# A gated-linear-attention layer with a mixture of experts: VectorE's third product ahead of a residual half

## The chip, the cores and the metric

One Trainium2 chip, one NeuronCore. The metric is the device time in microseconds (us) of one execution, as the median of several.

## The reference

One decoder layer on 1024 tokens of width 1024, in float32. Cut to what matters:

```python
u = rms_norm(x, mix_norm)
proj = u @ gla_w_in                      # q, k (4 heads of 128), v, g (4 heads of 192), r, mq
log_decay = log_sigmoid(r @ w_gate_up + b_gate) / 16
# gated linear attention, causal, per head:  S_t = diag(exp(g_t)) S_{t-1} + k_t v_t^T ; o_t = S_t^T q_t
o = rms_norm(o, out_gain) * silu(g)
mem_o = softmax(mq @ mem_k^T / 8) @ mem_v            # 4 heads over 256 memory rows
h = x + concat([o, mem_o]) @ w_out
out = rms_norm(h + moe(rms_norm(h)))     # top-1 group, top-2 of its 4 experts, 16 experts
```

## The kernel before

The kernel has four stages: normalising and projecting the tokens (to about 295 us of the profiled span), the mixing steps (about 300 to 605 us), routing, and the expert products with the final norm.

The change is in the mixing steps. The tokens are in 8 tiles of 128. There are 10 steps, and in step s up to three tiles are in flight: `a` = s does its attention scores, `b` = s - 1 its outputs, its state and its output projection, and `c_` = s - 2 its residual and router. All three are there in six steps, those with `a` from 2 to 7. Each engine has its own instruction stream with an order written out by hand, and semaphores between them; an engine works through its stream in order.

The scores of a tile are made in seven levels (`LEVELS = 7`). Each level has a product on VectorE, `level(a, lvl)`: keys and queries times a decay factor, into one of two buffers `level_op`. GpSimd makes the argument of the factor (`exponent`, lines 719 to 727), ScalarE its exponential (`factor`, lines 871 and 874). TensorE then makes the four heads' scores (`scores(a, lvl)`, line 1577), and VectorE keeps them under a mask (`keep(a, lvl)`, line 1169, with a small memset that carries its waits). "The third level's product" is `level(a, 2)`. Products of level 0 to 5 have line 1154, the last one line 1152.

TensorE's order in a step is `scores(a, 0)`, the router of an older tile, `outputs(b)` (lines 1594 and 1595), one product of the output projection of `c_`, `scores(a, 1)`, `state_products(b)` (line 1604), three products of that projection, `scores(a, 2)`, `memory_logits(a)` (line 1614), two products, `scores(a, 3)`, the turned keys (line 1473), four products, `scores(a, 4)`, two products, and the rest. One product of the projection is two instructions in the profile (line 1686). The projection has 8 products for each half of 512 columns, both halves in the same bank (bank 7), so that the first product of the second half waits until VectorE has added the first half to the residual (`h_added`). The third of the three products before `scores(a, 2)` ends the first half.

VectorE's part of a step begins with `level(a, 1)` and `keep(a, 0)`, then the state update of `b` (line 1220, four instructions, waits for `state_products`), then `add_residual(c_, 0)` (line 1187, waits for the tile of `x` and for the first half of the projection), then `level(a, 2)` and `keep(a, 1)`, the gated outputs of `b` (line 1237, four instructions), `decay_queries(a)` (line 1181), `level(a, 3)`, `keep(a, 2)`, the maxima of the memory logits (line 1247), and `level(a, 4)`. A level's product waits for its factor and until the scores two levels back have left `level_op`:

```python
dve.wait_ge(exp_ready, n + 1)
hold(dve, scores_filled, g - 1)
```

GpSimd makes the argument of a later level when `fac_used` tells that an older factor has been taken, which a product or a decay reports. The tile of `x` for the residual is fetched by SyncE's queue (line 580) once the tile before has left.

Of the kernel before, what the change touches and what calls it, by code (L numbers as in the profile page):

```python
# [55 lines left out]
def hybrid_layer(nc, x, mem, mix_norm, ffn_norm, mem_norm, final_norm, gla_w_in, gla_w_gate_up,  # L56
# [46 lines left out]
    with ExitStack() as ctx:  # L103
# [87 lines left out]
        def heads_of(bank):  # L191
            return psum[bank][:, :].rearrange("p (h t) -> p h t", h=HEADS)

        def cols(bank, n, parts):
            return psum[bank][:, 0:n].rearrange("p (a b) -> p a b", a=parts)
# [136 lines left out]
        def item(t, what):  # L332

            return t * ITEMS + ITEM[what]
# [5 lines left out]
        def level_no(t, lvl):  # L340
            return t * LEVELS + lvl

        def half(lvl):
            return (P // 2) >> lvl
# [102 lines left out]
        def step_last(a):  # L447

            return a is None or a == TILES - 1

        def keys_and_queries(t, s):

            both = blocks[:, t, K_AT:K_AT + 2 * KEY]
            return bass.AP(both.tensor, both.offset, [list(both.ap[0]), [2 * s, KEY // (2 * s)], [KEY + s, 2], [1, s]])
# [12 lines left out]
        def hold(eng, sem, value):  # L467

            if not (isinstance(value, int) and value <= 0):
                eng.wait_ge(sem, value)  # L470
# [567 lines left out]
        def _(dve):  # L1038
# [107 lines left out]
            def level(t, lvl):  # L1146

                g, n, s = level_no(t, lvl), item(t, lvl), half(lvl)
                dve.wait_ge(exp_ready, n + 1)
                hold(dve, scores_filled, g - 1)  # L1150
                if lvl == LEVELS - 1:
                    dve.tensor_tensor(level_op[:, g % 2, :], blocks[:, t, K_AT:K_AT + KEY], fac[:, n % 3, :], ALU.mult).then_inc(fac_used, 1)
                else:
                    dve.tensor_tensor(level_op[:, g % 2, :].rearrange("p (r x s) -> p r x s", x=2, s=s), keys_and_queries(t, s),  # L1154
                                      fac[:, n % 3, :].rearrange("p (r x s) -> p r x s", x=2, s=s), ALU.mult).then_inc(fac_used, 1)

            def keep(t, lvl):


                g, s = level_no(t, lvl), half(lvl)  # L1160
                wait_apart((scores_filled, g + 1), (scores_kept, g), (o_filled, t - 1))
                mask = masks[:, lvl:lvl + 1, :].to_broadcast([P, HEADS, P])
                to = scoresT[:, t % 2, :].rearrange("p (h t) -> p h t", h=HEADS)
                of = heads_of(g % 2)
                if lvl < LEVELS - 1:
                    mask = mask.rearrange("p h (b x s) -> p h b x s", x=2, s=s)[:, :, :, 1, :]
                    to = to.rearrange("p h (b x s) -> p h b x s", x=2, s=s)[:, :, :, 1, :]
                    of = psum[g % 2][:, 0:KEY // 2].rearrange("p (h b s) -> p h b s", h=HEADS, s=s)
                dve.copy_predicated(to, mask, of).then_inc(scores_kept, 1)

            def decay_keys(t):
                n = item(t, "k")
                dve.wait_ge(exp_ready, n + 1)
                hold(dve, kdT_filled, t)
                dve.tensor_tensor(k_decayed[:, :, :], heads_in(t, K_AT), fac[:, n % 3, :].rearrange("p (h t) -> p h t", h=HEADS), ALU.mult).then_inc(fac_used, 1)
# [29 lines left out]
            def mix_dve(a, b, c_):  # L1205
                if a is not None:
                    if a == 0:
                        level(a, 0)
                        decay_keys(a)
                    level(a, 1)  # L1210
                    keep(a, 0)
                    if a >= 3:
                        add_bias(a - 3)
                if b is not None and b < TILES - 1:
                    dve.wait_ge(kv_filled, b + 1)
                    dve.wait_ge(o_filled, b + 1)
                    dve.wait_ge(decay_ready, b + 1)
                    hold(dve, state_done, b)
                    for h in range(HEADS):
                        ins = dve.scalar_tensor_tensor(state[:, h, :], state[:, h, :], decay_all[:, h:h + 1],  # L1220
                                                       cols(4 + h // 2, 2 * DV, 2)[:, h % 2, :], ALU.mult, ALU.add)
                    ins.then_inc(state_done, 1)
                if c_ is not None:
                    add_residual(c_, 0)
                if c_ == TILES - 1:
                    early_low(0, 2)
                    early_low(1, 0)
                    early_low(1, 1)
                if a is not None:
                    level(a, 2)  # L1230
                    keep(a, 1)
                if b is not None:
                    dve.wait_ge(o_rstd_ready, b + 1)
                    gate = blocks[:, b, G_AT:G_AT + MIX]
                    for h in range(HEADS):
                        part = slice(h * DV, (h + 1) * DV)
                        ins = dve.scalar_tensor_tensor(mixed[:, part], cols(2 + h // 2, 2 * DV, 2)[:, h % 2, :], o_rstd[:, h:h + 1],
                                                       gate[:, part], ALU.mult, ALU.mult)
                    ins.then_inc(mix_ready, 1)
                if a is not None:  # L1240
                    decay_queries(a)
                    level(a, 3)
                    keep(a, 2)
                    hold(dve, probs_ready, a)
                    for n in (0, 1):
                        dve.wait_ge(attn_filled, 2 * a + n + 1)
                        ins = dve.tensor_reduce(neg_max[:, 2 * n:2 * n + 2], cols(4 + n, 512, 2), AX.X, ALU.max, negate=True)
                    ins.then_inc(negmax_ready, 1)
                    level(a, 4)
                    keep(a, 3)  # L1250
                    level(a, 5)
                if c_ is not None:
                    add_residual(c_, 1)
                if a is not None:
                    keep(a, 4)
                if b is not None:
                    dve.wait_ge(cat_filled[1], b + 1)
                    hold(dve, proj_filled, 2 * b - 2)
                    dve.tensor_copy(catT[:, b % 2, 4:8, :], heads_of(3)).then_inc(cat_taken[1], 1)  # L1259
                if a is not None:  # L1260
                    level(a, 6)
                if c_ is not None and c_ < TILES - 1:
                    normed_rows(c_)
                if c_ == TILES - 2:
                    early_low(0, 0)
                    early_low(0, 1)
                if a is not None:
                    keep(a, 5)
                    dve.wait_ge(probsT_filled[1], a + 1)
                    hold(dve, mem_filled, a)  # L1270
                    dve.tensor_copy(probsT[:, 2:4, :, :].rearrange("p h m t -> p (h m) t"), heads_of(5)).then_inc(probsT_taken[1], 1)
                if c_ is not None:
                    dve.wait_ge(uT_filled[1], c_ + 1)
                    hold(dve, router_filled, c_)
                    dve.tensor_copy(uT[:, 4:8, :], heads_of(3)).then_inc(uT_taken[1], 1)
                if a is not None:
                    if a + 1 < TILES:
                        level(a + 1, 0)
                    keep(a, 6)
                    if a + 1 < TILES:  # L1280
                        decay_keys(a + 1)
                    hold(dve, mem_taken, a)
                    dve.reciprocal(row_inv, row_sum).then_inc(row_inv_ready, 1)
                    dve.wait_ge(row_inv_ready, a + 1)
                    dve.wait_ge(mem_filled, a + 1)
                    hold(dve, cat_filled[1], a)
                    dve.tensor_tensor(mixed[:, MIX:MIX + MEMW].rearrange("p (e u d) -> p u e d", e=2, u=2),
                                      psum[6][:, 0:MEMW].rearrange("p (u e d) -> p u e d", u=2, e=2),
                                      row_inv.rearrange("p (u e) -> p u e", u=2).unsqueeze(3).to_broadcast([P, 2, 2, MHD]),
                                      ALU.mult).then_inc(mem_taken, 1)  # L1290
                if c_ is not None and step_last(a):
                    add_bias(c_)
# [552 lines left out]
```

## Time and profile before

| | us |
|---|---|
| median of 3 runs | 909.72 |
| lowest, highest | 909.55, 912.21 |
| the profiled execution, its own time | 912.61 |
| span in its profile | 910.6 |
| TensorE matmul busy | 795.3 |
| VectorE busy | 454.2 |
| ScalarE busy | 369.7 |
| GpSimd busy | 212.3 |

PE is TensorE's matmuls, PEld its weight loads, DVE VectorE, ACT ScalarE, POOL GpSimd, SP SyncE. A time in brackets behind an instruction is how long its engine sat idle before it, and what ended that.

### The profile page before, as it was taken

The page shows a single profiled execution, that of the slowest core. Times are in us where ns is not written, and L with a number is a line of the kernel's source. Part 1 is how long each engine was busy: PE and PEld are TensorE (multiplying, and loading weights), DVE is VectorE, ACT ScalarE, POOL GpSimd, SP SyncE. Part 2 cuts the span into 40 slices and gives each one's busy share as a digit, 9 for nine tenths or more (in the row PEclk, how much of TensorE's full clock was granted, in tenths as well). Part 3 has the DMA queues.
Part 4 walks back from the last instruction along what each step waited for, and adds up shares of the span by engine and source line. Part 5 has one row for each costly group of instructions (what it writes and reads, how often), then busy time and mean ns, then how long its engine had stood idle before and what let it go on. Part 6 is the DMA issues. An engine that isn't in the chain of part 4 may idle for free.

```text
span 910.6 us, 13028 instructions
## 1 busy us (share of the span) xinstructions
PE 795.3 (87%) x4078; PEld 650.2 (71%) x4079; DVE 454.2 (50%) x722; ACT 369.7 (41%) x610; POOL 212.3 (23%) x317
## 2 busy tenths in 40 slices
PE   5899999999999679999999999955999999999600
PEld 4798777789999577667667666434888888788500
DVE  5812332321121654544644643475885799664167
ACT  5613355532111462323323322401866688553122
POOL 2430000000000643424424430002321323111085
PEclk9999999999999579999999999966999999999855
DMA  8422111111110700203243224356798699966296
GB/s 309 135 51 59 35 46 47 35 35 53 53 36 1 277 1 1 90 28 116 85 170 116 71 93 162 115 187 222 271 400 329 239 391 404 372 238 221 100 312 260
DMA packets 61196, 140.26 MB, mean 154 GB/s; under 512 B 3744, under 2 KB 23232, under 8 KB 61152
## 3 DMA queue, kind: packets, MB, share of 16 engines
q1 hardware_dynamic: 51024, 104.41, 32.5%
q0 software_dynamic: 6528, 22.16, 7.3%
q10 hardware_dynamic: 3600, 13.11, 3.5%
q8 instruction: 27, 0.44, 0.2%
q14 instruction: 17, 0.14, 0.0%
HBM read 106.11 MB, written 33.55 MB: 153 GB/s over the span
## 4 chain that ended last, share of the span: by engine, by line
PE 73%; DMA 10%; DVE 6%; ACT 3%; POOL 3%; issue 3%; DVEq 0%; SPq 0%; ACTq 0%; POOLq 0%
PE bank L1519 28%; PE bank L1686 12%; PE bank L1779 10%; DMA staging<-in_w_up 6%; PE bank L1473 6%; PE bank L1800 5%; PE bank L1577 5%; PE bank L1666 1%; DMA activations<-y_rows,region_a 1%; DMA region_a<-in_x 1%; POOL activations L781 1%; PE bank L1645 1%; DVE work L1154 1%; PE bank L1614 1%; PE bank L1594 1%
## 5 line engine op out<-in xcount | busy, mean ns | idle before, releaser
L1779 PE MATMUL bank<-weight_parts,rowsT_parts 128*128 (+1 forms) x576 | 143.3, 398 | 3.0 <-DVE work L1432 1.6
L1519 PE MATMUL bank<-weight_pieces,xT_parts 128*128 128x384 f32 (+1 forms) x768 | 136.4, 337 | 0.6 <-DVE xT_parts L1064 0.5
L1519 PEld LDWEIGHTS bank<-weight_pieces,xT_parts 128*128 128x128 f32 x768 | 134.6, 188 | 1.3 <-DVE xT_parts L1064 0.8
L1686 PE MATMUL bank<-weight_ring,region_a 128*128 128x512 f32 x256 | 124.6, 619 | 1.8 <-DVE region_a L1259 1.0
L1779 PEld LDWEIGHTS bank<-weight_parts,rowsT_parts 128*128 128x128 f32 x576 | 107.2, 190 | 26.2 <-issue 2.7
L1519 PE MATMUL bank<-xT_parts,weight_pieces 128*128 128x512 f32 x480 | 111.6, 392 | 0.0
L1399 DVE TENSOR_TENSOR weight_parts<-staging,weight_parts x43 | 98.3, 2286 | 18.5 <-ACT weight_parts L973 17.3
L726 POOL TENSOR_TENSOR work<-activations 128x256 f32<-128x256 f32 x56 | 39.6, 707 | 289.2 <-DVE activations L1077 241.2
L1519 PEld LDWEIGHTS bank<-xT_parts,weight_pieces 128*128 128x128 f32 x480 | 89.4, 188 | 24.3 <-issue 6.1
L1069 DVE TENSOR_TENSOR weight_pieces<-work,weight_pieces 128x1024 fp32r<-128x1024 f32 (+2 forms) x30 | 32.6, 1086 | 124.0 <-ACT weight_pieces L815 123.9
L1577 PEld LDWEIGHTS bank<-work 128*128 128x128 f32 x384 | 55.6, 217 | 42.6 <-DVE work L1154 23.8
L973 ACT ACTIVATE weight_parts<-staging x43 | 82.6, 1920 | 5.9 <-issue 3.5
L1686 PEld LDWEIGHTS bank<-weight_ring,region_a 128*128 128x128 f32 x256 | 46.8, 196 | 43.7 <-issue 42.0
L815 ACT ACTIVATE weight_pieces<-work 128x1024 fp32r<-128x1024 f32 (+2 forms) x30 | 28.5, 949 | 120.5 <-PE bank L1519 120.5
L1577 PE MATMUL bank<-work 128*128 128x64 f32 x384 | 57.0, 299 | 22.8 <-DVE work L1154 22.7
L1800 PE MATMUL bank<-weight_parts,hidT_parts 128*128 (+1 forms) x288 | 71.4, 398 | 2.1 <-DVE hidT_parts L1409 2.0
L1800 PEld LDWEIGHTS bank<-weight_parts,hidT_parts 128*128 128x128 f32 x288 | 54.8, 191 | 14.8 <-DVE hidT_parts L1409 2.3
L760 POOL COPY region_a<-region_a 128x1 int32 (+1 forms) x24 | 24.2, 1008 | 158.6 <-PE bank L1473 158.6
L874 ACT ACTIVATE work<-work 128x512 f32<-128x512 f32 x64 | 38.9, 628 | 44.0 <-POOL work L727 44.0
L1154 DVE TENSOR_TENSOR work<-activations,work 128x512 f32<-128x512 f32 x48 | 34.1, 711 | 34.1 <-ACT work L874 34.1
L663 POOL TENSOR_TENSOR stat<-stat,eps 128x1 f32<-128x1 f32 (+1 forms) x26 | 5.4, 206 | 181.6 <-ACT region_a L886 90.5
L727 POOL TENSOR_TENSOR work<-activations 128x256 f32<-128x256 f32 x56 | 42.3, 755 | 0.0
(229 smaller groups left out, 1061.1 us busy)
## 6 DMA issues: line engine op xcount, KB each, us to landing
staging<-in_w_up SPq DMA_DIRECT2D x28, 1024.0 KB, 10.0
staging<-in_w_down SPq DMA_DIRECT2D x15, 1024.0 KB, 10.3
y_rows<-zeros SPq DMA_DIRECT2D x8, 1024.0 KB, 8.0
y_rows<-region_a ACTq DMA_DIRECT2D x12, 512.0 KB, 7.0
y_rows<-work ACTq DMA_DIRECT2D x12, 512.0 KB, 6.5
work<-in_gla_w_in SPq DMA_DIRECT2D x10, 512.0 KB, 3.7
work<-in_gla_w_in SPq DMA_DIRECT2D x12, 384.0 KB, 3.3
activations<-in_x SPq DMA_DIRECT2D x8, 512.0 KB, 8.3
```

The lines of the kernel that those rows point to most:

```text
L726: pool.tensor_tensor(fh[:, :, 0, :], mid, bh[:, :, 0, :], ALU.subtract)
L727: pool.tensor_tensor(fh[:, :, 1, :], bh[:, :, 1, :], mid, ALU.subtract).then_inc(arg_ready, 1)
L874: act.activation(fac[:, n % 3, :], fac[:, n % 3, :], ACT.Exp, scale=GATE_SCALE).then_inc(exp_ready, 1)
L973: act.activation(slot_of(p, 0, slice(0, PIECE), e), raw_of(p, e), ACT.Copy).then_inc(part_high[p], 1)
L1154: dve.tensor_tensor(level_op[:, g % 2, :].rearrange("p (r x s) -> p r x s", x=2, s=s), keys_and_queries(t, s), fac[:, n % 3, :].rearrange( ...
L1399: dve.tensor_tensor(slot_of(p, 1, share, e), raw_of(p, e), slot_of(p, 0, share, e).bitcast(f32), ALU.subtract).then_inc(part_low[p], 1)
L1473: ins = pe.transpose(dst, src, ident[:, :])
L1519: ins = pe.matmul(o, stationary, moving, start=(k0 + k == 0 and a + c == 0), stop=(k0 + k == KD - 1 and a == 1))
L1577: ins = pe.matmul(to, op[:, h, :], later_half, start=True, stop=True)
L1686: ins = pe.matmul(psum[bank][:, :], catT[:, t % 2, k, :], w_out_half[n][:, k, :], start=(k == 0), stop=(k == KD - 1))
L1779: ins = pe.matmul(psum[2 + 4 * u][:, :], rowsT[u][:, a, p * KD // 2 + k, :], slot_of(p, b, slice(k * 2 * FF, (k + 1) * 2 * FF), e), start= ...
L1800: ins = pe.matmul(psum[4 + n][:, :], hidT[:, u, a, k, :], slot_of(2, b, slice(k * D + n * 512, k * D + n * 512 + 512), e), start=(k == 0 a ...
```

## The change

In a mixing step VectorE issues `level(a, 2)` directly behind the state update of `b`, ahead of `add_residual(c_, 0)`; before, it came behind it. `keep(a, 1)` stays where it was. Nothing is added or removed. Where `c_` is None (the first two steps) or `a` is None (the last two), the order of the instructions is the same as before.

```diff
@@ -1220,6 +1220,8 @@
                         ins = dve.scalar_tensor_tensor(state[:, h, :], state[:, h, :], decay_all[:, h:h + 1],
                                                        cols(4 + h // 2, 2 * DV, 2)[:, h % 2, :], ALU.mult, ALU.add)
                     ins.then_inc(state_done, 1)
+                if a is not None:
+                    level(a, 2)
                 if c_ is not None:
                     add_residual(c_, 0)
                 if c_ == TILES - 1:
@@ -1227,7 +1229,6 @@
                     early_low(1, 0)
                     early_low(1, 1)
                 if a is not None:
-                    level(a, 2)
                     keep(a, 1)
                 if b is not None:
                     dve.wait_ge(o_rstd_ready, b + 1)
```

## Rows read from the trace of the kernel before

**Rows 1.** The page: shares of the chain that ended last, by engine.

```profile
PE 73%; DMA 10%; DVE 6%; ACT 3%; POOL 3%; issue 3%; DVEq 0%; SPq 0%; ACTq 0%; POOLq 0%
```

**Rows 2.** Waits of TensorE, 355 to 560 us: total us, times, longest us.

```profile
PE bank L1577 <- DVE work L1154: 9.1, 6, 1.9
```

**Rows 3.** Timeline of TensorE, step a = 3: start, us, instruction.

```profile
394.86 2.74 PE L1686 MATMUL bank<-weight_ring,region_a 128*128 128x512 f32 x6
399.05 1.11 PE L1577 MATMUL bank<-work 128*128 128x64 f32 x8 [1.45 <-DVE work L1154]
400.08 1.14 PE L1614 MATMUL bank<-mem_kT,mqT 64*128 64x256 f32 x8
401.15 1.98 PE L1686 MATMUL bank<-weight_ring,region_a 128*128 128x512 f32 x4
402.97 1.00 PE L1577 MATMUL bank<-work 128*128 128x64 f32 x8
```

**Rows 4.** Timeline of VectorE, the same step.

```profile
395.06 1.39 DVE L1220 SCALAR_TENSOR_TENSOR work<-work,stat,bank 128x192 f32<-128x192 f32 x4 [5.50 <-PE bank L1604]
397.70 0.69 DVE L1187 TENSOR_TENSOR region_a<-region_a,bank 128x512 f32<-128x512 f32 x1 [1.25 <-PE bank L1686]
398.31 0.68 DVE L1154 TENSOR_TENSOR work<-activations,work 128x512 f32<-128x512 f32 x1
398.92 0.44 DVE L1169 COPY_PREDICATED work<-masks,bank 128x256 f32<-128x256 uint8 x1
...
399.25 1.39 DVE L1237 SCALAR_TENSOR_TENSOR work<-bank,stat,activations 128x192 f32<-128x192 f32 x4
400.56 0.68 DVE L1181 TENSOR_TENSOR work<-activations,work 128x512 f32<-128x512 f32 x1
401.15 0.68 DVE L1154 TENSOR_TENSOR work<-activations,work 128x512 f32<-128x512 f32 x1
...
405.60 0.69 DVE L1154 TENSOR_TENSOR work<-activations,work 128x512 f32<-128x512 f32 x1 [2.21 <-ACT work L874]
```

**Rows 5.** Timeline of ScalarE, the same step.

```profile
387.15 0.63 ACT L874 ACTIVATE work<-work 128x512 f32<-128x512 f32 x1 [1.87 <-POOL work L727]
...
396.06 0.63 ACT L874 ACTIVATE work<-work 128x512 f32<-128x512 f32 x1 [2.09 <-POOL work L727]
```

**Rows 6.** Timeline of GpSimd, the same step.

```profile
395.41 0.61 POOL L727 TENSOR_TENSOR work<-activations 128x256 f32<-128x256 f32 x1
399.07 0.73 POOL L726 TENSOR_TENSOR work<-activations 128x256 f32<-128x256 f32 x1 [3.05 <-DVE work L1154]
...
401.32 0.99 POOL L726 TENSOR_TENSOR work<-activations 128x256 f32<-128x256 f32 x1 [0.94 <-DVE work L1181]
```

**Rows 7.** Timeline of TensorE, step a = 2.

```profile
364.24 1.54 PE L1614 MATMUL bank<-mem_kT,mqT 64*128 64x256 f32 x8
365.70 3.23 PE L1686 MATMUL bank<-weight_ring,region_a 128*128 128x512 f32 x4
368.77 1.00 PE L1577 MATMUL bank<-work 128*128 128x64 f32 x8
```

**Rows 8.** Stretches of steps a = 2 and 3: us, busy PE, PEld, DVE, ACT, POOL, then PEclk.

```profile
365.00:367.00 2.00, 2.00 (x6) 0.84 (x5) 2.00 (x6) 0.00 (x0) 1.53 (x3) 0.50 0.00 0
...
395.00:400.00 5.00, 3.55 (x15) 1.76 (x13) 3.69 (x11) 0.63 (x1) 1.95 (x4) 1.00 0.00 0
```

**Rows 9.** The chain of waits, steps a = 4 and 5: start, us, what.

```profile
433.25 1.11 PE bank L1577 x8
...
453.57 12.94 DMA region_a<-in_x
...
466.53 0.04 DVE region_a L1187
...
467.87 1.11 PE bank L1577 x8
```

**Rows 10.** Timeline of SyncE's queue at the end of mixing.

```profile
601.92 0.70 SPq L608 DMA_DIRECT2D staging<-in_w_down  x1
```

## The prediction

> **What bounds the kernel now.** I read the page's chain first: 73% of what ended last is TensorE and only 6% VectorE [rows 1]. So an edit of VectorE's order pays only where TensorE waits for VectorE. The waits of TensorE over the steps in question say where that is: 9.1 us in six waits, all of one kind, scores behind a level's product [rows 2]. Six is the number of steps in which tiles a, b and c_ are all in flight, and the only steps that the change reorders.
>
> The timeline of TensorE shows the wait. The six projection instructions end at 394.86 + 2.74 = 397.60, and the third level's scores begin at 399.05, after 1.45 us of idleness [rows 3]. VectorE shows why: it is done with the state update at 396.45, sits idle 1.25 us for the projection's first half, adds the residual at 397.70, and only then makes the product, from 398.31 to 398.99 [rows 4]. TensorE starts 0.06 us behind it. The product itself needed nothing from the projection. In all but one of the six steps the wait is 1.45 us; in step a = 5 it is 1.9 us [rows 2], because the residual waits for the tile of x there, whose transfer takes 12.94 us and lands at 466.51 [rows 9].
>
> **The change, part by part.** Nothing is added or removed, and no transfer is moved; one VectorE instruction per step changes place with another. So the sum is made of when things become ready.
>
> *The product at its new place.* Four instructions of the state update's kind are followed by the next 1.31 us after their start (399.25 to 400.56 in rows 4), so the product can start at 395.06 + 1.31 = 396.37 and end at 397.05; TensorE can use it from 397.11. Could its own waits hold it? The factor of level 2 is the ScalarE exponential at 387.15, done at 387.78, 8.6 us before [rows 5]. The buffer is free once level 0's scores are done, before the step's state products. Back to back, TensorE's groups start 0.16 us before the modelled end of the group ahead (401.15 + 1.98 against 402.97 in rows 3), so it asks for these scores at 397.44. The product is 0.33 us early. The stall there goes altogether: 399.05 - 397.44 = 1.61 us, and 0.11 us more since a group of scores behind a stall takes 1.11 us and one without 1.00 us [rows 3]. That is 1.72 us per step if nothing else comes up.
>
> *The residual.* Its release by the projection stays at 397.70, later than the product's end, so it isn't delayed. It ends at 398.39. TensorE needs it for the second half, now at 401.15 - 1.72 = 399.43: a margin of 1.0 us. In step a = 5 the residual ends at about 466.51 + 0.02 + 0.69 = 467.22. TensorE's scores end there now at 467.87 + 1.11, and the logits behind them take about 1.07 us (400.08 to 401.15 in rows 3); less the 2.15 us that this step could win (1.9 + 0.16 + 0.11) it comes to the second half at about 467.9, still behind the residual.
>
> *What is late next.* The fourth level's product. From the residual's start VectorE has today 401.15 + 0.68 - 397.70 = 4.13 us to its end, with one product in between that now lies ahead; the place of a product is 0.61 us (398.31 to 398.92 in rows 4). So it ends at 397.70 + 4.13 - 0.61 = 401.22 and TensorE can begin at 401.28. TensorE, gaining the whole 1.72 us, would ask for it at 402.97 - 1.72 = 401.25. So these scores are met a few hundredths late, and above all too late for their weight load to go ahead: I price them in the stalled form, 401.28 + 1.11 = 402.39 against 402.97 + 1.00 = 403.97 now. **The step gains 1.58 us**, bounded by VectorE from the residual to the fourth product. The fourth factor itself is ready at 396.69 [rows 5].
>
> In step a = 5 the same chain starts from the late residual, at 466.53 [rows 9], and gives 466.53 + 3.58 + 1.11 = 471.22 for the end of the fourth scores. Now, with the distances of rows 3 from the third scores (402.97 + 1.00 - 399.05 = 4.92 us), it is 467.87 + 4.92 = 472.79. That is 1.57 us. Its longer stall isn't won in full.
>
> Step a = 2 is another case. Its gap is followed by TensorE at the lower of its two clock levels, 0.50 of full speed or 1.2 GHz from 365 us on [rows 8], where the logits take 1.54 us and the four projection instructions 3.23 us [rows 7], against 1.14 and 1.98 us in the other step [rows 3]. TensorE gets later to its fourth scores, so VectorE isn't the bound and the step gains the full 1.72 us if the clock does the same.
>
> *Behind the fourth scores* VectorE is 0.61 us earlier than now until the fifth product, which waits 2.21 us for ScalarE today [rows 4], and that factor follows the turned keys of TensorE; everything from there on is as far from TensorE's work as before. GpSimd's next argument, started by the product's end at 399.07 [rows 6], starts 1.9 us earlier and nobody waits for it then.
>
> *GpSimd beside VectorE.* With both operands in SBUF the product may be held by a GpSimd instruction. GpSimd's last one ends at 395.41 + 0.61 = 396.02, before 396.37, so they miss each other. GpSimd's instruction started beside the fourth product takes 0.99 us instead of 0.73 [rows 6]. If the meeting fell upon VectorE with the same 0.61 us, the third product would come 0.28 us after it is asked for, a cost I keep for the low end of the gain. The Trainium skill, SBUF — State Buffer, "Who interferes with whom", says that a VectorE instruction with two SBUF inputs and a GpSimd one that reads SBUF exclude each other, and the second waits until the first is done. By that rule the sum is as it is, with a clear 0.35 us between the two.
>
> **The sum.** 4 x 1.58 + 1.57 + 1.72 = **9.6 us**. Bounds for the gain: 1.72 us in every step is 10.3 us. Below, the fourth product later by another 0.28 us in each of six steps leaves 7.9 us. What remains of the gain downstream: the first expert weights are issued at 601.92, behind the last projection [rows 10], so that stream and the routing both move with the end of mixing. Against the profiled execution's own 912.61 us (span 910.6 and 2.0 around it) this gives 903.0 us. The median of the runs is 909.72, 2.9 us less, so for the median I forecast 909.72 - 9.6 = **900.1 us**.
>
> **The rivals.**
> - *The clock's slow stretch goes too.* For it: TensorE stood still 1.45 us shortly before its clock fell in step a = 2 [rows 7, 8], and that idleness goes. Against: the five other steps have the same gap or a longer one, and the clock stays at 1.00 through it and behind it, as in the stretch from 395 to 400 us [rows 8]; the four others read the same. Then the step is bound by VectorE: its residual comes 1.34 us before its third scores as in rows 3 and 4 (397.70 against 399.05), at 361.85, so the fourth scores end at 361.85 + 3.58 + 1.11 = 366.54 instead of 369.77; gain 3.2 us in this step, 11.1 in all, 898.6 us. The Trainium skill, TensorE: Matmul & The Clock Gate, Part 1, says that lack of activity halves the clock and sustained activity restores it; by that rule the denser steps could only help. Chance 0.14.
> - *The wait moves to the fourth scores at a larger price.* Half of the gain is lost if VectorE reaches the fourth product 0.8 us later than worked out, by waits of the instructions in between. For it: these scores have no margin at all. Against: that stretch runs without a gap today. 909.72 - 4.8 = 904.9 us. Chance 0.09.
> - *The gain is absorbed behind mixing*, if the weight stream were tied to something else than the end of mixing. Against it is the order of issue [rows 10]. 909.7 us. Chance 0.03.
> - *Slower: the product holds up the residual.* VectorE works in order; a product that waited for its factor would hold the residual, the projection's second half and all behind. With the residual at 397.70 + d the fourth product is late by d, so the step loses when d is over 1.58 us: the third product would have to start after 397.70 + 1.58 - 0.61 = 398.67, 2.3 us later than it can. For a loss of 0.3% (2.7 us) it takes 0.45 us more in each of six steps: 912.4 us. The factor is there 8.6 us ahead [rows 5], so I give it 0.02.
> - *The forecast*, gain 7.9 to 10.3 us: 0.72.
>
> **How the numbers follow.** The forecast's own cases span 909.72 - 10.3 = 899.4 to 909.72 - 7.9 = 901.8. The runs before reach from 909.55 to 912.21, and a median of three may fall on the upper kind, 2.5 us higher. The range goes down to 898.0, past the clock rival, and up to 903.8. What lies outside are most of the second rival, the third and the fourth, 0.14 together. A measurement of this kernel can tell about 0.3%, or 2.7 us, from no change. Faster by more: 0.72 + 0.14 + 0.09 = 0.95; the same 0.03; slower 0.02.
>
> **What would show it.** In the profile after, TensorE's waits behind a product in the six steps should be gone or under 0.1 us each, and sit at the fourth scores; line 1154 should come 0.6 us or more before line 1187, beginning where the state update ends; the residual should begin 0.09 us behind the projection as now; a step of 34.2 us (399.05 to 433.25 in rows 3 and 9) should take 32.6 us. The forecast is wrong if the gap is there at another line, if the residual begins later than the projection's end, or if the end of mixing moves by 9.6 us and the end of the kernel doesn't.

## The result, and the profile after

The changed kernel has a median of 898.4 us (896.79 to 898.57, 4 runs), the kernel before in the same comparison 910.97 us (909.55 to 917.05, 4 runs). The ratio is 0.9846, with a 95% interval of 0.9811 to 0.9881: faster by 1.2 to 1.9%. The profiled execution took 898.5 us with a span of 896.8.

The forecast was 900.1 us against 909.72, a ratio of 0.9894, with a range of 898.0 to 903.8. The median of 898.4 us is inside it. But the same range as ratios to the 909.72 it was made from is 0.9871 to 0.9935, and the measured ratio is below that. The direction and the order of the waits were right. The size, 9.6 us, was too small: the two medians differ by 12.6 us. The step of the forecast that failed is step a = 2, whose stretch of half clock went away with the gap.

TensorE's waits, 340 to 560 us of the profile after (the answer to [rows 2]):

```profile
PE bank L1687 <- DVE region_a L1187: 0.8, 1, 0.8
PE bank L1667 <- DVE work L1288: 0.7, 1, 0.7
PE bank L1578 <- DVE work L1154: 0.6, 1, 0.6
```

The 9.1 us in six waits have become one wait of 0.6 us for a product. It is in step a = 5. Lines behind the edit are one higher than before: 1578 is the scores' line, 1615 the memory logits', 1687 the projection's, 1238 the gated outputs'.

Step a = 3, TensorE (the answer to [rows 3]):

```profile
390.68 2.74 PE L1687 MATMUL bank<-weight_ring,region_a 128*128 128x512 f32 x6
393.25 1.00 PE L1578 MATMUL bank<-work 128*128 128x64 f32 x8
394.19 1.14 PE L1615 MATMUL bank<-mem_kT,mqT 64*128 64x256 f32 x8
395.25 1.98 PE L1687 MATMUL bank<-weight_ring,region_a 128*128 128x512 f32 x4
397.11 1.10 PE L1578 MATMUL bank<-work 128*128 128x64 f32 x8
```

and VectorE (the answer to [rows 4]):

```profile
390.88 1.39 DVE L1220 SCALAR_TENSOR_TENSOR work<-work,stat,bank 128x192 f32<-128x192 f32 x4 [5.51 <-PE bank L1605]
392.19 0.68 DVE L1154 TENSOR_TENSOR work<-activations,work 128x512 f32<-128x512 f32 x1
393.52 0.69 DVE L1187 TENSOR_TENSOR region_a<-region_a,bank 128x512 f32<-128x512 f32 x1 [0.65 <-PE bank L1687]
394.14 0.44 DVE L1169 COPY_PREDICATED work<-masks,bank 128x256 f32<-128x256 uint8 x1
...
396.37 0.68 DVE L1154 TENSOR_TENSOR work<-activations,work 128x512 f32<-128x512 f32 x1
```

The third product now lies in the idle time ahead of the residual (1154 stands ahead of 1187); 0.65 us of that time are left. The third scores follow the projection without a gap, at 393.25, in their short form of 1.00 us. The fourth come in the form of 1.10 us, 0.06 us behind the end of their product (396.37 + 0.68 = 397.05). From the start of the six projection instructions to the end of the fourth scores it is 397.11 + 1.10 - 390.68 = 7.53 us, against 402.97 + 1.00 - 394.86 = 9.11 us in [rows 3]: 1.58 us, as forecast.

Step a = 2, TensorE (the answer to [rows 7]):

```profile
360.63 1.00 PE L1578 MATMUL bank<-work 128*128 128x64 f32 x8
361.56 1.13 PE L1615 MATMUL bank<-mem_kT,mqT 64*128 64x256 f32 x8
362.62 1.98 PE L1687 MATMUL bank<-weight_ring,region_a 128*128 128x512 f32 x4
364.49 1.10 PE L1578 MATMUL bank<-work 128*128 128x64 f32 x8
```

Here the granted clock no longer falls to 0.50 of full speed. The logits take 1.13 us where they took 1.54, the four projection instructions 1.98 where they took 3.23. This was a rival with a chance of 0.14.

The distance from the state products of one step to those of the next makes it countable (line 1604 before, 1605 after, in the timelines of TensorE):

| step | a = 2 | 3 | 4 | 5 | 6 |
|---|---|---|---|---|---|
| before, us | 35.84 | 34.20 | 34.20 | 34.62 | 34.21 |
| after, us | 32.62 | 32.63 | 32.62 | 33.39 | 32.62 |

Step a = 7 gains 1.56 us, by the starts of the memory outputs that end it. The six steps gain 3.22 + 1.57 + 1.58 + 1.23 + 1.59 + 1.56 = 10.8 us.

### The profile page after: what moved, and what is told of

Read it like the earlier page. It is cut to its first block and busy times, and to the rows that moved or that the text cites. A ratio compares the mean times of both kernels' runs of the same rounds, so it can differ in the third digit from the quotient of the medians.

```text
span 896.8 us, 13028 instructions
## 1 busy us (share of the span) xinstructions
PE 789.2 (88%) x4078; PEld 647.3 (72%) x4079; DVE 454.1 (51%) x722; ACT 369.8 (41%) x610; POOL 209.9 (23%) x317
## 5 line engine op out<-in xcount | busy, mean ns | idle before, releaser
L1687 PE MATMUL bank<-weight_ring,region_a 128*128 128x512 f32 x256 | 120.5, 602 | 1.8 <-DVE region_a L1260 1.0
L1578 PE MATMUL bank<-work 128*128 128x64 f32 x384 | 56.9, 298 | 13.8 <-DVE work L1154 13.6
```

The costliest lines, as they stand in the source:

```text
L1578: ins = pe.matmul(to, op[:, h, :], later_half, start=True, stop=True)
L1687: ins = pe.matmul(psum[bank][:, :], catT[:, t % 2, k, :], w_out_half[n][:, k, :], start=(k == 0), stop=(k == KD - 1))
```

## The experiments

The comparisons that follow took more executions of both kernels. Over all of them the kernel before has 58 executions with a median of 911.3 us (909.45 to 918.47), the changed one 15 with a median of 898.5 us (896.1 to 904.96): 12.8 us.

**The kernel before again.** No edit.

> The kernel before, unchanged, for how much it varies. Theory A (the slow stretch of TensorE's clock in step a = 2 belongs to the idle gap there): its trace shows again a stretch at 0.50 behind the third scores of step a = 2, with the logits at about 1.5 us and the four projection instructions at about 3.2 us, and a ratio of 1.00 to the kernel before. Theory B (that stretch was the luck of one execution): the clock stays at 1.00 there and the four projection instructions take 1.98 us, as in step a = 3.

911.31 us, 12 runs; ratio 1.0008 (0.9981 to 1.0035). The trace has the slow stretch again. TensorE in step a = 2:

```profile
361.97 1.10 PE L1577 MATMUL bank<-work 128*128 128x64 f32 x8 [1.45 <-DVE work L1154]
363.00 1.74 PE L1614 MATMUL bank<-mem_kT,mqT 64*128 64x256 f32 x8
364.67 3.03 PE L1686 MATMUL bank<-weight_ring,region_a 128*128 128x512 f32 x4
```

Theory A holds so far. The step takes 35.85 us, as in the first profile.

**The changed kernel again, twice.** No edit.

> The changed kernel, unchanged. Worked out, 9.6 us of gain are the order alone, 1.6 us more are the clock of step a = 2, and about 2.5 us are the same work outside the six steps at other clocks and waits. Theory A: ratio 0.988 (9.6 + 1.6 = 11.2 us of 910) or a little below. Theory B (the rest was luck): 0.9894 (9.6 us). If 14 us were real, 0.9846 again.

900.89 us, 5 runs (898.17 to 904.08); ratio 0.9872 (0.9837 to 0.9908).

> The changed kernel once more, for how often the slow stretch of the clock near 320 to 332 us falls on it (one profile of two had it, worth 5.2 us) and for the size of the gain without it. Counted from the traces, the six steps give 11.0 us and the end of mixing another 1 to 2 us: executions without the slow stretch at 898 to 899 us against 910 to 912 of the kernel before, those with it near 904.

898.16 us, 6 runs (896.1 to 904.96); ratio 0.9873 (0.9845 to 0.9901). Both ratios come out near theory A's 0.988, at 11.6 to 11.7 us, but both intervals also take in theory B's 0.9894: the times alone don't decide. The executions fall apart in two kinds: 3 of these 11 lie at 903.9 to 905.0, the others at 896.1 to 900.9. The profile of the first of the two runs is of the upper kind, 904.08 us, and shows where the difference is. Stretch from 319 to 332 us: busy PE, PEld, DVE, ACT, POOL, then the granted clock, in that execution

```profile
319.00:332.00 13.00, 13.00 (x56) 13.00 (x55) 3.74 (x10) 7.14 (x8) 1.22 (x2) 0.51 0.00 0
```

and in the profile after:

```profile
319.00:332.00 13.00, 10.47 (x78) 9.88 (x77) 6.86 (x19) 9.81 (x19) 4.41 (x8) 0.98 0.00 0
```

This is the first mixing step and the start of the second, which the change doesn't touch. The clock doesn't fall at 319 us: it reads 0.50 from 300 to 319 us in both profiles. In one it is back at 1.00 from 320 us, in the other only from 332 us, though TensorE had been busy without a gap since 314.90 us. The kernel with the old order in step a = 2, further down, has the long form too. Of the kernel before no profile has it; that 8 of its 58 executions are at 915.67 us or more speaks for it, but doesn't show it. The longer stretch is worth 5.4 us (the state products of step a = 1 start at 332.78 instead of 327.64, with the start of mixing 0.3 us earlier), and how often it meets either kernel in a handful of runs moves the ratio.

**The new order in step a = 2 alone, and in all but step a = 2.** The condition on the moved product, the second kernel's in brackets:

```diff
-                if a is not None:
+                if a is not None and a <= 2:          # (a != 2)
                     level(a, 2)
                 if c_ is not None:
                     add_residual(c_, 0)
...
                 if a is not None:
+                    if not (a <= 2):                  # (a != 2)
+                        level(a, 2)
                     keep(a, 1)
```

> Only step a = 2 has the new order, the five later steps the old one. By the order alone it gains 1.7 us; theory A: 3.2 us (ratio 0.9965), and the gaps of 1.45 us stay in steps 3 to 7, none in step 2. Theory B: 1.7 us (0.998).

907.9 us, 12 runs; ratio 0.9966 (0.9946 to 0.9985). TensorE in step a = 2:

```profile
360.99 1.00 PE L1580 MATMUL bank<-work 128*128 128x64 f32 x8
361.92 1.13 PE L1617 MATMUL bank<-mem_kT,mqT 64*128 64x256 f32 x8
362.98 1.98 PE L1689 MATMUL bank<-weight_ring,region_a 128*128 128x512 f32 x4
```

> Steps a = 3 to 7 have the new order, step a = 2 the old one. Gain by the order 4 x 1.58 + 1.57 = 7.9 us, less about 0.35 us because x comes late in step a = 5: 7.5 us, ratio 0.9917. Theory A: the clock falls to 0.50 behind the gap of step a = 2 again, as before; theory B: it may or may not. Whatever the gain of the changed kernel is above this one is what step a = 2 is worth: 3.2 us by A, 1.7 by B.

902.45 us, 7 runs; ratio 0.9911 (0.9881 to 0.9942). TensorE in step a = 2:

```profile
367.78 1.10 PE L1580 MATMUL bank<-work 128*128 128x64 f32 x8 [1.45 <-DVE work L1154]
368.81 1.54 PE L1617 MATMUL bank<-mem_kT,mqT 64*128 64x256 f32 x8
370.29 3.23 PE L1689 MATMUL bank<-weight_ring,region_a 128*128 128x512 f32 x4
```

One step alone brings 3.1 us of 911.5, as 3.2 worked out for theory A, though theory B's 0.998 is still just within the interval; the traces decide. This last profile met the slow stretch at 320 us and reached its third scores of step a = 2 5.8 us later than the first experiment (367.78 against 361.97), and the clock fell behind the gap all the same. In the study, all three profiles with the old order in step a = 2 show the fall (a mean clock of 0.83 over 363 to 373 us, which is 3.4 us at 0.50), the first one among them, and none of the ten with the new order (the profile after, and nine of the experiments): there step a = 2 is as long as the steps behind it. So the slow stretch of step a = 2 belongs to the gap in that step, and removing the gap is worth 1.6 us more there than in the steps that keep their clock. Why steps 3 to 7 with the same gap kept their clock isn't shown. Of the six, step a = 2 is the one that comes soonest after a stretch with other idle time: step a = 1 has waits of 2.08, 0.65 and 1.93 us ahead of its scores, between 330 and 340 us, in the first profile of before (2.08, 0.45 and 1.93 us in the profile after). The clock falls there too, and reads 0.50 from 335 to 344 us before, from 334 to 343 us after. The Trainium skill, TensorE: Matmul & The Clock Gate, Part 1, says that the clock is withheld by default and released by activity. The fall in step a = 2, which comes behind 1.45 us of idleness and is gone without it, agrees in the direction. The first mixing step of the execution of 904.08 us doesn't: TensorE was busy for 13.00 of 13 us from 319 us on, and the clock averaged 0.51.

**One more product of VectorE, behind the residual or ahead of it.** It is 128x384, into a tile of its own. A form with a whole 128x512 product, written a second time into the tile of the decayed queries, has no time: nothing in it orders the two writes.

```diff
                 if c_ is not None:
                     add_residual(c_, 0)
...
+                if a is not None and c_ is not None:
+                    extra_queries(a)        # in the other kernel: ahead of add_residual(c_, 0)
                 if a is not None:
                     decay_queries(a)
```

> The changed kernel with one more VectorE product of 128x384 (three heads of the decayed queries once more, into a tile of its own; the output stays that of the reference) between the residual and the fourth product in each of the six steps. A 128x512 product takes a place of 0.61 us, so this one is estimated at 0.48 us. If VectorE bounds the step there with no slack, as worked out, each step is 0.48 us longer: 33.1 us instead of 32.62, 2.9 us in all, ratio 0.990 where the changed kernel has 0.987 or less. If TensorE bounds it, the cost is less.

Steps of 33.09 us, 33.89 in step a = 5. The median is 899.03 us, 4 runs; ratio 0.9874 (0.9853 to 0.9895). VectorE and TensorE in step a = 3:

```profile
396.38 0.55 DVE L1181 TENSOR_TENSOR scratch<-activations,work 128x384 f32<-128x384 f32 x1
396.85 0.68 DVE L1187 TENSOR_TENSOR work<-activations,work 128x512 f32<-128x512 f32 x1
397.45 0.68 DVE L1155 TENSOR_TENSOR work<-activations,work 128x512 f32<-128x512 f32 x1
```

```profile
398.19 1.10 PE L1586 MATMUL bank<-work 128*128 128x64 f32 x8 [0.35 <-DVE work L1155]
```

> The same extra product, but between the third product and the residual, in VectorE's idle 0.65 us. It is hidden whole: steps at 32.62 us as in the changed kernel. If the residual's place in the order mattered in itself, or the sequencer's time for one more instruction did, the steps would be up to 0.5 us longer, as in the run with the extra product behind.

Steps of 32.62 us, 33.33 in step a = 5; 899.95 us, 4 runs; ratio 0.9883 (0.9862 to 0.9904). VectorE in step a = 3:

```profile
391.64 0.69 DVE L1155 TENSOR_TENSOR work<-activations,work 128x512 f32<-128x512 f32 x1
392.24 0.55 DVE L1181 TENSOR_TENSOR scratch<-activations,work 128x384 f32<-128x384 f32 x1
392.98 0.69 DVE L1193 TENSOR_TENSOR region_a<-region_a,bank 128x512 f32<-128x512 f32 x1 [0.18 <-PE bank L1695]
```

The extra product takes a place of 0.47 us (396.38 to 396.85). Behind the residual it costs its whole place, 33.09 against 32.62, and TensorE waits for it; ahead of the residual it costs nothing and shortens the idle time from 0.65 to 0.18 us. That is the bound of the forecast: VectorE from the residual to the fourth product, without slack. The medians of the whole kernels don't show it. The kernel with the 2.9 us longer steps (5 x 0.47 + 0.56) is 0.9 us faster than the other, which says how far four runs can be trusted here. Its profile is shorter elsewhere: 35.80 us from the state products of step a = 7 to the projection's next wait for the residual (523.10 to 558.90), where the profile with the extra product in the gap takes 37.01 us (519.98 to 556.99). The granted clock differs there, with TensorE busy in all of the stretch, behind a wait of 0.66 us in one profile and of 0.67 us in the other. With the extra product in the gap it averages 0.57:

```profile
547.00:551.00 4.00, 4.00 (x14) 2.97 (x14) 0.24 (x1) 0.00 (x0) 0.00 (x0) 0.57 0.95 351
```

and with it behind the residual, at about the same place of the work, it stays at 1.00:

```profile
550.00:554.00 4.00, 4.00 (x26) 3.52 (x26) 0.24 (x1) 0.00 (x0) 0.00 (x0) 1.00 1.07 393
```

**More of VectorE's work ahead of the residual.** First `keep(a, 1)`, then also the gated outputs of b:

```diff
                 if a is not None:
                     level(a, 2)
+                    keep(a, 1)
+                if a is not None and b is not None:      # the second kernel only
+                    gated_outputs()
                 if c_ is not None:
                     add_residual(c_, 0)
...                                                      # both are gone from their old places
```

> As the changed kernel, and keep(a, 1) too is ahead of the residual, in VectorE's idle 0.65 us there. If VectorE from the residual to the fourth product bounds the step, that product comes 0.33 us earlier, the fourth scores no longer run in the stalled form, and a step takes 32.5 us instead of 32.62: 0.1 us in each of five steps and 0.3 us more in step a = 5, 0.9 us in all, too little to tell by the times; the trace tells it. If that is not the bound, the steps stay at 32.62 us.

Steps of 32.48 us, 32.71 in step a = 5; 899.82 us, 4 runs; ratio 0.9877 (0.9861 to 0.9894).

> As e5, and the gated outputs of b (1.31 us) are ahead of the residual as well where a is in flight. The residual then starts about 1.0 us later than the projection's end and ends at the moment TensorE wants the second half: steps at 32.5 us if the margin of 1.0 us that was worked out is right, up to 0.3 us longer than that if it is smaller. In step a = 5, where x comes late, the work done ahead hides the lateness: 0.6 us less than in the changed kernel.

Steps of 32.48 us, a = 5 among them; 898.0 us, 4 runs (894.08 to 901.33); ratio 0.9846 (0.9809 to 0.9883). VectorE in step a = 3:

```profile
392.68 0.44 DVE L1169 COPY_PREDICATED work<-masks,bank 128x256 f32<-128x256 uint8 x1
...
393.02 1.39 DVE L1228 SCALAR_TENSOR_TENSOR work<-bank,stat,activations 128x192 f32<-128x192 f32 x4
394.32 0.68 DVE L1187 TENSOR_TENSOR region_a<-region_a,bank 128x512 f32<-128x512 f32 x1
394.91 0.68 DVE L1181 TENSOR_TENSOR work<-activations,work 128x512 f32<-128x512 f32 x1
395.52 0.69 DVE L1154 TENSOR_TENSOR work<-activations,work 128x512 f32<-128x512 f32 x1
```

and TensorE:

```profile
394.07 1.13 PE L1619 MATMUL bank<-mem_kT,mqT 64*128 64x256 f32 x8
395.13 1.98 PE L1691 MATMUL bank<-weight_ring,region_a 128*128 128x512 f32 x4
396.95 1.00 PE L1582 MATMUL bank<-work 128*128 128x64 f32 x8
```

The residual ends at 395.00, and the second half of the projection starts at 395.13: the margin of 1.0 us is there, and this order uses it nearly up. The fourth scores are back in their short form. With VectorE's bound out of the way a step is only 0.14 us shorter, so TensorE's own work is the next bound. By the traces this order is worth 5 x 0.14 + 0.9 = 1.6 us against the profile after; the times can't tell that.

**The next x ahead of the early weights.** In the order of SyncE's queue:

```diff
                 sp.dma_start(h_tile, x[0, at_tile(t), :]).then_inc(x_tile_loaded, 16)
+                early_loads(t - 1)       # was behind tile_traffic(t - 1)
                 sp.wait_ge(h_added, 2 * t + 2)
```

> The changed kernel with the three early weight pieces (and the two later ones) issued behind the next tile's x instead of ahead of it. The fetch of x for step a = 5 then takes about 8 us instead of 13, the residual of step a = 5 waits for the projection, and that step takes 32.62 us instead of 33.24 to 33.39: 0.6 to 0.8 us. Nothing else changes. If the weights of the experts were then late, it would show as a wait behind their loads at the end of mixing.

Step a = 5 takes 32.62 us like the others; 898.12 us, 4 runs; ratio 0.9848 (0.9831 to 0.9864). The residual of that step waits for the projection now, behind 0.65 us of idle time as in the other steps, and no new wait of TensorE shows up to the routing. SyncE's queue:

```profile
444.69 0.33 SPq L580 DMA_DIRECT2D region_a<-in_x  x1
445.12 2.62 SPq L590 DMA_DIRECT2D activations<-in_w_up  x3
```

**Both.**

> The gated outputs and keep ahead of the residual, and the next x ahead of the early weights. By the traces the first makes the steps 32.48 us with the late x already hidden, and the second has nothing left to hide: 1.5 us less than the changed kernel, the same as the first alone, 0.9835 to the kernel before. If the two add up it would be 2.3 us.

Steps of 32.48 us, the same as with the gated outputs alone: nothing adds up. 899.19 us, 6 runs (897.21 to 902.38); ratio 0.987 (0.985 to 0.989). Its profile has the slow stretch at 320 us. No version is shown to be faster than the changed kernel.

## Why the prediction was wrong, point by point

**Where the time goes today** was right: the gap ahead of the third scores, in six steps, behind a product that needed nothing from what it stood behind. It went in all six.

**The product at its new place** was right to the hundredth: it starts 1.31 us behind the state update, and TensorE has it before it asks. GpSimd's instruction and the product miss each other, as worked out: one ends at 391.85, the other starts at 392.19.

**The residual** was right: it begins 0.1 us behind the projection and TensorE has it in time, in step a = 5 too, where it ends at 459.54 + 0.69 = 460.23 us and the second half starts at 460.50. Its margin of 1.0 us shows in the run with the gated outputs ahead.

**What is late next** was right: the fourth product, and 1.58 us per step, against 1.57 to 1.59 measured in steps 3, 4, 6 and, at 1.56, 7. The two runs with an extra product show that the bound lies behind the residual and not ahead of it; the runs with more work ahead of it show TensorE's own bound 0.14 us below.

**Step a = 5** was 1.57 us and measured 1.23 in the first pair of profiles. x came later in the profile after: counted from the start of the state update, the residual that waits for it began 466.53 - 463.46 = 3.07 us on before, and 459.54 - 456.13 = 3.41 us on after. Over all profiles of either order this step takes 34.62 to 34.84 us before and 33.08 to 33.39 us after. On their means, 34.76 and 33.24, it is 1.5 us. The term holds for the means; the forecast had left out that x can come later.

**Step a = 2** is the step of the forecast that failed. It was priced at 1.72 us "if the clock does the same", and gained 3.22 us. The rival that the slow stretch goes too had 3.2 us for it and a chance of 0.14. The argument against it was that five other steps have the same gap and keep their clock. That doesn't speak against a tie between gap and fall in the step where both are seen; it only says that the gap alone is not enough. The runs show the fall with the gap each time and never without it.

**The sum.** With that step right it is 11.1 us, the figure of the rival; the traces give 10.8 to 11.1. The kernels differ by 12.8 us over all executions. The 1.7 to 2.0 us that are left lie outside the six steps, where the forecast had the gain passed on and nothing added. In the first pair, whose spans differ by 13.8 us, 10.8 are the six steps, 1.0 lies ahead of them, 1.3 between them and the routing and 0.8 behind that, all in work that the change doesn't reorder. From the state products of step a = 7 to the first matmul of the routing the two profiles of the kernel before take 78.96 and 78.73 us, the three of the changed kernel 76.13, 76.13 and 73.92. Step a = 7's gain is in that; without it 1.9 us are left on the means. But the profile with the old order in all steps but a = 2 takes 77.70 us, which less the 1.56 us of step a = 7 is the changed kernel's 76.1. In the first profile of before part of it is the last projection at half clock, 597 to 600 us:

```profile
597.00:600.00 3.00, 3.00 (x6) 1.25 (x5) 1.88 (x1) 0.00 (x0) 0.00 (x0) 0.50 0.00 0
```

The experiments with the new order in step a = 7 spread there from 73.9 to 77.1 us, with the same work behind the steps. Stretches at 0.50 come and go there under the same order, as the two kernels with the extra product showed. Whether the kernel before falls into the slower cases because of its order or by chance stays open.

**The base** hid part of the miss. The 909.72 us were a median of three; over 58 executions it is 911.3. From that base the same sum gives 901.7 us and a range of 899.6 to 905.4. That 898.4 us lies within the stated range is owed to a base that was 1.6 us low, and to the 0.6 us that the range left below the clock rival; it doesn't speak for the sum.

## What to carry to other kernels

Where an in-order engine idles for an input, look for the next instruction in its stream that doesn't need that input and that another engine waits for; price the move by what then is late next, as the gap itself (1.45 us) and the gain (1.58 us) are not the same number. When a stretch of half clock lies right behind a gap that the change removes, give that rival a large chance: here it came true in every profile, though five other gaps as long or longer had no such stretch behind them. Read gains of under 0.5% from the distances between the same instructions of two traces: here they repeat to 0.02 us, except in step a = 5 with its late x, while medians of four executions went the wrong way.

## What the runs showed of the hardware

TensorE's granted clock can stay at 0.50, its lower level of 1.2 GHz, with TensorE busy throughout, and for how long differs between executions of one program: in two of the changed kernel's three profiles it is back at 1.00 from about 320 us, in the third only from 332 us. That is worth 5.4 us, or 0.6% of this kernel, without a change in the program. A gap of 1.45 us was followed by 3.4 us at 0.50 in one step, in three profiles of three, and by no such stretch in the steps behind it. A group of eight score matmuls behind a stall takes 1.10 us against 1.00 us in the flow, also where the stall is too short to be listed as a wait.
